# Stick-breaking attention heads two at a time on the halves of the array, softplus in one VectorE instruction

## The edit

The units are paired: one unit of an even head with the same unit of the next head, 16 pairs in all. For each group of columns the two heads' logits products follow one another, one on rows 0 to 63 and one on rows 64 to 127 of the array; likewise the two value products, one on each half of the array's columns. The mask's product with the identity comes right behind the logits, before the logarithms, and not behind the sums. ScalarE takes |z| from PSUM, exp(-|z|) and ln(1 + ...), and VectorE makes softplus max(z, 0) + ln(...) in one instruction that reads PSUM; the matrices of ones and of the triangle carry the minus sign. The copy to the high part and the copy of the heads' output move from ScalarE to VectorE, the latter once for two heads. The sums run two pairs behind the logits, the values three pairs.

```diff
-B_LAG = 4
+N_BU = 4 * BH
+N_BP = N_BU // 2
+B_LAG = 2
+PROBS = 4
+
+
+def b_at(idx):
+
+    return 2 * (idx // 8) + idx % 2, idx % 8 // 2
...
+        prob = at("prob", [P, PROBS, 512], F32, region + 8 * T * 4)
...
+            def b_add(idx, lhs, rhs, rows, o, n):
+                return nc.tensor.matmul(ps[0:rows, idx % 6, o:o + n], lhs, rhs, start=False, stop=True,
+                                        skip_group_check=True)
+
+            def b_logits(first):
+
+                pair = (first, first + 1)
+                for g, (kind, kt, o, n) in enumerate(GROUPS[b_at(first)[1]]):
+                    for idx in pair:
+                        qk(b_at(idx)[0], kind, kt, ps[0:K_ROWS[kt], idx % 6, o:o + n], g == 0)
+                for idx in pair:
+                    u = b_at(idx)[1]
+                    if u == 0:
+                        mm = b_add(idx, ident_r[0:80, 0:80], negm_r[0:80, 0:80], 80, 256, 80)
+                    else:
+                        for _, kt, o, n in GROUPS[u]:
+                            nm, m0 = (P - 16, 16) if kt == 0 else (P, 0)
+                            mm = b_add(idx, ident_r[:], negm_r[:, m0:m0 + nm], P, o, nm)
+                    mm.then_inc(b_z, 1)
...
+            def b_values(first):
+
+
+                pair = (first, first + 1)
+                u = b_at(first)[1]
+                pe.wait_ge(b_prob, first + 2)
+                if first == 0:
                     pe.wait_ge(vt_taken, 12)
+                if u == 0 and first >= 8:
+                    pe.wait_ge(b_out, first // 8)
+                for g, (kind, kt, o, n) in enumerate(GROUPS[u]):
                     rows = K_ROWS[kt]
+                    for idx in pair:
+                        h = b_at(idx)[0]
+                        r, vc = 64 * (h % 2), 512 + 64 * h
+                        if kind == "s":
+                            v = v_cache[:, 1, kt, 64 * h:64 * h + 64] if kt < 4 else vs4[0:80, vc:vc + 64]
+                            dst, start = ps[r:r + 64, 7, 0:64], kt == 0
+                        else:
+                            v = v_nat[0:rows, kt, vc:vc + 64]
+                            dst, start = ps[r:r + 64, 6, Q_FROM[kt]:512], kt == 4
+                        mm = nc.tensor.matmul(dst, v, prob[0:rows, idx % PROBS, o:o + n], start=start, stop=True,
+                                              skip_group_check=True)
+                        if g == len(GROUPS[u]) - 1:
+                            mm.then_inc(b_av, 1)
...
+            for j in range(N_BP + B_LAG + 1):
+                if 0 <= j - B_LAG < N_BP:
+                    for idx in (2 * (j - B_LAG), 2 * (j - B_LAG) + 1):
+                        b_sums(idx)
+                if j < N_BP:
+                    if j == 0:
                         pe.wait_ge(caches_in, 48)
                         pe.wait_ge(samples_copied, 4)
                         pe.wait_ge(free_qkv, 2 + 2 * N_QKV)
+                    if j == 1:
                         pe.wait_ge(free_qkv, 4 + 2 * N_QKV)
+                    if j == 2:
                         pe.wait_ge(rope_step, 8)
+                    if j >= 3:
+                        pe.wait_ge(b_prob, 2 * j - 4)
+                    b_logits(2 * j)
+                if j == N_BP + B_LAG:
                     a_scores(0, (0,))
+                if j > B_LAG:
+                    b_values(2 * (j - B_LAG - 1))
...
-                    nc.scalar.copy(ones_r[:], ones)
-                    nc.scalar.copy(tri_r[:], tri)
+                    nc.scalar.mul(ones_r[:], ones, -1.0)
+                    nc.scalar.mul(tri_r[:], tri, -1.0)
...
+            for j in range(N_BP + B_LAG):
+                if j >= B_LAG:
+                    for idx in (2 * (j - B_LAG), 2 * (j - B_LAG) + 1):
+                        act.wait_ge(b_cum, idx + 1)
+                        if idx >= PROBS:
+                            act.wait_ge(b_av, idx - PROBS + 1)
+                        for rows, o, n in UNITS[b_at(idx)[1]]:
+                            e = nc.scalar.activation(prob[0:rows, idx % PROBS, o:o + n], ps[0:rows, idx % 6, o:o + n],
+                                                     ACT.Exp)
+                        e.then_inc(b_prob, 1)
+                if j >= N_BP:
+                    continue
+                pair = (2 * j, 2 * j + 1)
+                units = UNITS[j % 4]
+                for idx in pair:
+                    act.wait_ge(b_z, idx + 1)
+                    if idx >= 4:
+                        act.wait_ge(b_lo, idx - 3)
+                    for rows, o, n in units:
+                        e = nc.scalar.activation(t_abs[idx % 4][0:rows, o:o + n], ps[0:rows, idx % 6, o:o + n], ACT.Abs)
+                    e.then_inc(b_abs, 1)
+                for idx in pair:
+                    act.wait_ge(b_abs, idx + 1)
+                    for rows, o, n in units:
+                        t = t_abs[idx % 4][0:rows, o:o + n]
+                        e = nc.scalar.activation(t, t, ACT.Exp, scale=-1.0)
                     e.then_inc(b_exp, 1)
+                for idx in pair:
+                    act.wait_ge(b_exp, idx + 1)
+                    for rows, o, n in units:
+                        t = t_abs[idx % 4][0:rows, o:o + n]
                         e = nc.scalar.activation(t, t, ACT.Ln, bias=1.0)
                     e.then_inc(b_ln, 1)
...
+            def softplus(idx):
                 dve.wait_ge(b_ln, idx + 1)
+                for rows, o, n in UNITS[b_at(idx)[1]]:
+                    t = t_abs[idx % 4][0:rows, o:o + n]
+                    last = nc.vector.scalar_tensor_tensor(t, ps[0:rows, idx % 6, o:o + n], 0.0, t, ALU.max, ADD)
+                last.then_inc(b_soft, 1)
+
+            def log_parts(idx, rows, o, n):
+                h, u = b_at(idx)
+                return (t_abs[idx % 4][0:rows, o:o + n],
+                        *(lg[u][0:rows, (h // 2) % LOG_BUFS[u], h % 2, o:o + n] for lg in (log_hi, log_lo)))
+
+            def log_high(idx):
+                u, c = b_at(idx)[1], idx // 8
+                dve.wait_ge(b_soft, idx + 1)
+                if c >= LOG_BUFS[u]:
+                    dve.wait_ge(b_cum, 8 * (c + 1 - LOG_BUFS[u]))
+                for rows, o, n in UNITS[u]:
+                    t, hi, _ = log_parts(idx, rows, o, n)
+                    last = nc.vector.tensor_copy(hi, t)
+                last.then_inc(b_hi, 1)
+
+            def log_low(idx):
                 dve.wait_ge(b_hi, idx + 1)
+                for rows, o, n in UNITS[b_at(idx)[1]]:
+                    t, hi, lo = log_parts(idx, rows, o, n)
+                    last = TT(lo, t, hi.bitcast(F32), SUB)
                 last.then_inc(b_lo, 1)
 
+            def b_taken(c):
+                dve.wait_ge(b_av, 8 * c + 8)
+                nc.vector.tensor_copy(qkv[:, 20 + c, N_META:KP], ps[:, 6, :])
+                nc.vector.tensor_copy(qkv[:, 20 + c, KP:T], ps[:, 7, 0:64]).then_inc(b_out, 1)
+
+            for j in range(N_BP):
+                if j >= 6 and j % 4 == 2:
+                    b_taken(j // 4 - 1)
+                for part in (softplus, log_high, log_low):
+                    for idx in (2 * j, 2 * j + 1):
+                        part(idx)
+            b_taken(BH // 2 - 1)
```

More of the change, by code:

```diff
@@ L142 @@
 Q_FROM = [0, 112, 240, 368, 496]
-P_OFF = [0, 512, 912, 1184, 1584]
-S_OFF = [1328, 1392, 1456, 1520, 1600]
-B_COLS = 1664
+P_AT = [(3, 0), (2, 0), (1, 0), (1, 272), (0, 256)]
+S_AT = [0, 64, 128, 192, 272]
 UNITS = [
[L149 to L152, removed]
-]
-B_LAG = 4
+    [(128, 0, 256), (80, 256, 80)],
+    [(128, 0, 416)],
+    [(128, 0, 400)],
+    [(128, 0, 512)],
+]
+U_COLS = [336, 416, 400, 512]
+LOG_BUFS = [2, 1, 1, 1]
+N_BU = 4 * BH
[4 more added lines that the diff above has]
+    return 2 * (idx // 8) + idx % 2, idx % 8 // 2
 NA = 5 * AH
@@ L163 @@
 GROUPS = [
-    [("s", kt, S_OFF[kt] - 1328, 64) for kt in range(4)] + [("p", 4, 256, 16), ("s", 4, 272, 64)],
+    [("s", kt, S_AT[kt], 64) for kt in range(4)] + [("p", 4, 256, 16), ("s", 4, 272, 64)],
     [("p", 3, 272, 144), ("p", 2, 0, 272)],
@@ L247, in bass_hybrid_step @@
         off = m0_off
[L248 to L258, removed]
+        log_hi, log_lo = [], []
+        for u in range(4):
+            for part, name in ((log_hi, "log_hi"), (log_lo, "log_lo")):
+                part.append(at(f"{name}{u}", [P, LOG_BUFS[u], 2, U_COLS[u]], F32R, off))
+                off += LOG_BUFS[u] * 2 * U_COLS[u] * 4
+        w_hi1_off = raw_off + 3 * KC * P * 4
+        t_abs = [at(f"t_abs{k}", [P, 512], F32, o)
+                 for k, o in enumerate((off, off + 2048, w_hi1_off, w_hi1_off + 2048))]
+        assert off + 4096 <= region
+        prob = at("prob", [P, PROBS, 512], F32, region + 8 * T * 4)
         p_a = at("p_a", [P, 4, T], F32, region + 48 * T)
@@ L367, in bass_hybrid_step @@
         lam_step, lam_exp = sem("lam_step"), sem("lam_exp")
-        b_z, b_abs, b_exp, b_ln, b_log = sem("b_z"), sem("b_abs"), sem("b_exp"), sem("b_ln"), sem("b_log")
```

(97 more changed lines are left out.)

## The program it belongs to

```python
def stick_block(q, k, v, q_pos, k_pos, k_valid):
    z = jnp.einsum('bqhd,bkhd->bhqk', q, k).astype(jnp.float32) * (HEAD_DIM ** -0.5)
    mask = (k_pos[None, :] < q_pos[:, None]) & k_valid[None, :]
    log_1m = jnp.where(mask, jax.nn.log_sigmoid(-z), 0.0)
    after = lax.cumsum(log_1m, axis=3, reverse=True) - log_1m
    a = jnp.where(mask, jnp.exp(jax.nn.log_sigmoid(z) + after), 0.0)
    return jnp.einsum('bhqk,bkhd->bqhd', a.astype(v.dtype), v)
...
    a_out = sweep_query_blocks(lambda qb, qp: diff_attn_block(qb, akp, avp, qp, pos_pad, valid, lam), aqp, pos_pad)[:, :t]
    b_out = sweep_query_blocks(lambda qb, qp: stick_block(qb, bkp, bvp, qp, pos_pad, valid), bqp, pos_pad)[:, :t]
    h = finish_layer(h, a_out, b_out, a_g, b_g, w_o, g_ffn, w_pq, sub_keys, u, v, lam_init)
```

## The kernel as it stood

| what | before |
|---|---|
| time, median of 3 runs | 1848.34 us (1847.51 to 1858.36) |
| span of the profiled execution | 1846.6 us |
| TensorE busy (PE) | 1770.0 us, 96% |
| VectorE busy (DVE) | 1432.9 us, 78% |
| ScalarE busy (ACT) | 779.6 us, 42% |
| GpSimd busy (POOL) | 649.9 us, 35% |
| PE's share of the chain that ended last | 76% |

### Its profile

How to read it: one execution, slowest core, us unless ns; L and a number is a source line. 1 busy time by engine, 2 the same in 40 slices (tenths; PEclk the granted TensorE clock), 3 DMA queues, 4 the chain that set the end, 5 groups by cost and what they waited for, 6 DMA issues and landing times.

```text
span 1846.6 us, 26358 instructions
## 1 busy us (share of the span) xinstructions
PE 1770.0 (96%) x9675; PEld 1511.6 (82%) x9675; DVE 1432.9 (78%) x2750; ACT 779.6 (42%) x1555; POOL 649.9 (35%) x409
## 2 busy tenths in 40 slices
PE   6999999889999999999999999988999999999997
PEld 6999776559999899999999999987667676666764
DVE  4433676664678888999999999868787787788797
ACT  4112566553444433433778887522222222222222
POOL 1100000000000045555222355556565666475572
PEclk9999799789999999999999999999999999999999
DMA  6233100002222599999888899999999999999996
GB/s 220 69 133 122 45 1 1 1 1 84 69 81 77 168 357 361 356 355 349 285 273 282 295 375 362 378 400 343 375 396 390 403 389 388 401 382 392 401 388 212
DMA packets 153599, 478.22 MB, mean 259 GB/s; under 512 B 14896, under 2 KB 53808, under 8 KB 149888
## 3 DMA queue, kind: packets, MB, share of 16 engines
q1 hardware_dynamic: 96112, 264.62, 39.0%
q0 software_dynamic: 56928, 208.28, 30.6%
q10 hardware_dynamic: 432, 3.64, 0.5%
HBM read 419.47 MB, written 56.75 MB: 258 GB/s over the span
## 4 chain that ended last, share of the span: by engine, by line
PE 76%; DVE 16%; DMA 3%; ACT 2%; issue 2%; SPq 0%; POOL 0%; ACTq 0%; DVEq 0%
PE ps L1003 21%; PE ps L981 17%; PE ps L633 10%; PE ps L1012 8%; PE ps L918 5%; PE ps L969 3%; DVE ring L1737 3%; PE ps L723 3%; DVE w_lo L1339 3%; PE ps L714 2%; PE ps L766 2%; DVE hot L1718 1%; DMA raw<-w_tiles 1%; DMA g_in<-gates_scattered 1%; PE ps L845 1%
## 5 line engine op out<-in xcount | busy, mean ns | idle before, releaser
L981 PE MATMUL ps<-md_hi,w_hi 128*128 128x384 f32 x1024 | 357.3, 349 | 21.0 <-DVE w_lo L1339 20.8
L981 PE MATMUL ps<-md_hi,w_lo 128*128 128x384 f32 x1024 | 344.9, 337 | 0.0
L981 PE MATMUL ps<-md_lo,w_hi 128*128 128x384 f32 x1024 | 344.9, 337 | 0.0
L613 POOL DMA_INDIRECT ring<-u_rows,idx_a x128 | 199.2, 1556 | 364.5 <-DVE dots L1737 251.0
L613 POOL DMA_INDIRECT ring<-v_rows,idx_a x128 | 221.8, 1733 | 139.8 <-DVE acc L1747 109.2
L1339 DVE TENSOR_TENSOR w_lo<-raw,w_hi 128x1024 fp32r<-128x1024 f32 x176 | 215.2, 1223 | 60.7 <-ACT w_hi L1265 40.4
L1737 DVE CUSTOM_DVE_ANT_0 ring<-ring,x_n 128x1024 f32<-128x1024 f32 x192 | 229.9, 1222 | 9.5 <-DMA ring<-u_rows,idx_b 7.7
L1747 DVE SCALAR_TENSOR_TENSOR acc<-ring,actg,acc 128x1024 f32<-128x1024 f32 x188 | 234.6, 1281 | 0.0
L981 PEld LDWEIGHTS ps<-md_hi,w_hi 128*128 128x128 f32 x1024 | 193.8, 189 | 28.5 <-DVE w_lo L1339 27.5
L1003 PE MATMUL ps<-w_hi,p_hi 128*128 128x512 f32 x576 | 192.9, 416 | 7.3 <-DVE w_lo L1805 7.1
L981 PEld LDWEIGHTS ps<-md_lo,w_hi 128*128 128x128 f32 x1024 | 194.1, 190 | 0.0
(11 more groups left out here) (265 smaller groups left out, 3263.2 us busy)
## 6 DMA issues: line engine op xcount, KB each, us to landing
raw<-w_tiles SPq DMA_DIRECT2D x176, 512.0 KB, 5.8
v_buf<-v_rows SPq DMA_DIRECT2D x128, 512.0 KB, 10.8
gates_scattered<-g_st SPq DMA_DIRECT2D x24, 1024.0 KB, 6.5
g_in<-gates_scattered SPq DMA_DIRECT2D x32, 768.0 KB, 15.3
activated<-act_st SPq DMA_DIRECT2D x112, 192.0 KB, 4.5
act_in<-activated SPq DMA_DIRECT2D x28, 768.0 KB, 12.1
kv_t<-qkv ACTq DMA_DIRECT2D x3, 1184.0 KB, 4.6
xh<-x_t SPq DMA_DIRECT2D x8, 296.0 KB, 6.2
```

The source lines that it names most:

```text
L613: pool.indirect_dma_start(ring[slot][:], None, u_rows if table == "u" else v_rows, bass.IndirectOffsetOnAxis(ap=idx, axis=0)).then_inc(gat ...
L981: mm = nc.tensor.matmul(ps[:, slot, 0:ND], w[:, slot, kc, :], x[:, kc, :], start=(kc == 0 and j == 0), stop=(kc == KC - 1 and j == 2))
```

## A guess before measuring

TensorE was taken to bound the stick-breaking stage; 30 us from halved logits and values, less 3 us for the logarithm chain and 6 to 7 us for idle time and half clock, left about 20 us: 1828 us, range 1817 to 1842.

## Measured

Run time went down by 1.2%.

The changed kernel takes 1832.95 us (median of 6 runs, 1821.92 to 1836.86), the kernel before 1849.47 us beside it (6 runs, 1847.51 to 1861.2): a ratio of 0.9875 with a 95% interval of 0.9841 to 0.9908, so faster by 0.9 to 1.6%; the medians lie 16.5 us apart. (Medians are of all runs; the ratios compare undisturbed runs alone and are not the quotients of the medians. In the experiments the kernel before ran beside the others too: 1853.88 us, 13 runs, beside the first four, and 1851.42 us, 13 runs, beside the last two.) The execution profiled after took 1836.86 us, the slowest of the six; the one before 1848.34 us. The pair of traces therefore shows a smaller gain than the ratio, 1846.6 - 1835.1 = 11.5 us of span.

What follows compares the result with a forecast made beforehand.

Steps and rivals of the forecast that it cites:

- logits and values halve: Stick-breaking stage on TensorE: two heads' products run at once, saving some 7.4 of 27.7 us, 30 us over eight heads.
- The stages follow one another: After the stick-breaking stage: what it saves, about 20 us, reaches the kernel's end.
- The other side: Stick-breaking stage: TensorE's gaps hold the half clock throughout, 162 us, ending near 1890 us; slower by over 1%: chance 0.05.

Runs made afterwards that it cites:

- second set of runs: The changed kernel run once more with no edit, against the kernel before: 1826.60 us (4 runs), ratio 0.9861; its profiled execution took 1817.5 us.

## Looking back

### Why the prediction was right

The forecast was 1828 us (1817 to 1842), faster by about 20 us; measured were 1832.95 us beside 1849.47, a ratio of 0.9875 (0.9841 to 0.9908), and in a second set of runs 1826.60 us beside 1853.88, 0.9861 (0.9832 to 0.989). The medians lie 16.5 and 27.3 us apart. The main cause is that the logits and the value products of two heads run at the same time on the two halves of the array: two heads take 20.24 us of TensorE in place of 27.68, 29.8 us over eight heads. With the two heads' products kept apart and all else as changed, two heads took 28.37 us at the full clock, and the kernel was slower than before, ratio 1.0109 (1.0066 to 1.0151), with 92 us of half clock (a granted TensorE clock of 0.50) in its trace.

- *TensorE sets the pace of the stage, logits and values halve, 30 us in all.* Right, to the size. It rested on two places of the kernel before where products on different parts of the array already stood side by side and took 1.26 and 1.19 us for two, where one alone took 1.12. The Trainium skill's "TensorEngine Tiling (Array Packing)", section "Key Properties", says that tiles operate independently and can load weights and multiply in parallel; the trace agrees, for float32 and for both kinds of halves: 0.87 us for one 400-column logits product on 64 rows and 0.87 for two, 1.00 us and 1.01 for the values on 64 columns.
- *A pair of units, a quarter of two heads' work, costs 5.1 us of TensorE.* Right: 20.24 / 4 = 5.06 us.
- *The chain of ten instructions on ScalarE and VectorE that makes a pair's logarithms takes 6 us, just as long as TensorE leaves it, and costs 0.2 us a pair, 3 us in all.* Too careful: at the full clock TensorE goes on without a break, and waits only at the end, 2.0 us before the last sums. The chain took 5.84 us for a pair of 512-column units and 4.8 to 5.0 us for the other three pairs. One reason is the copy to the high part, which takes 419 ns for 512 columns on VectorE and not 0.6 us. The Trainium skill's "VectorE: DVE Perf Modes", section "The perf-mode tier table (the rule you actually need)", gives a float32 copy within SBUF twice the rate of an operation on two tensors; the trace agrees: from 256 to 512 columns the copy grows by 419 - 281 = 138 ns, the subtraction by 686 - 415 = 271.
- *VectorE, relieved from 10.7 to some 7 us per head, does not take the lead.* Right, at 6.0 us (23.72 of 40 us busy, 10.12 us per head); but the relief was not what made the gain. With the new softplus but the two heads' products apart, two heads took 28.37 us at the full clock, before 27.68. With two more passes per unit on VectorE, 38.70 us busy of 40, the kernel kept its ratio, 0.9859 (0.9829 to 0.989).
- *TensorE idles some 5 us before the first sums, the half clock stays or lengthens, and both give back 6 to 7 us.* The idle time was 3.05 us, and the rest varies from one execution to the next. With the 3 us of the step above 9 to 10 us were to go back; 7.8 went (29.8 - 22) where the half clock lasted 30.7 us, and 0.9 (29.8 - 28.9) where it lasted 13.7, shorter than the 20.5 us of the kernel before. That it was one number, and that the half clock could only lengthen, was the step that failed; the runs of both sets spread from 1817.5 to 1836.86 us. With this wait filled by products that nothing reads, the half clock was gone from the stage, the time 1811.67 us and the spread 2.3 us (1810.43 to 1812.7).
- *The stages follow one another, so the gain reaches the end.* Right: the first expert product starts 19.0 us and ends 19.4 us earlier in the first pair of traces. The second one took 7.2 us longer there, 574.1 us against 566.9, and 568.7 us in the second execution: one execution's, not a cost of the change; what made it is open.
- *The other side: the half clock through the whole stage, near 1890 us.* It did not come with the change; a long half clock came with the products of the two heads kept apart: 92 us of half clock in a stage of 155 us, and a median of 1883 us.

Open is what starts and ends the half clock. Filling the wait took it away from the changed kernel. In the kernel before the same filling left the time as it was, ratio 1.0002 (0.9979 to 1.0026), but there another wait, of 2.75 us, came 4 us later, and the half clock with it. With the products apart and the wait filled the half clock came although TensorE had not waited, so a wait is not all that brings it. Not tried was the pairing with the old softplus.

### What to carry to other kernels

Products that use only half of the array's rows or columns are worth pairing, on opposite halves and one right behind the other; whether they run together can be read ahead of the change, wherever a trace already has two such neighbours: compare their joint time with that of one alone. With the mask's product and a value product between the two logits products the gain was gone (28.37 us for two heads and not 20.24). After a change that shortens a stage, read the granted clock where the stage fills: here work put into three microseconds of idle TensorE took 15 us off (1826.60 to 1811.67 us), beside 27 us by the change (1853.88 to 1826.60 us). And look whether a wait that was filled comes back further on.

### What the runs showed of the hardware that was not expected

- Two products on opposite halves cost no more than one, to 0.01 us, in float32, for row halves (0.87 and 0.87 us for 400 columns) as for column halves (1.01 and 1.00 us for 512).
- The half clock can hold while TensorE is busy without a break: 40 of 40 us busy at a granted clock of 0.50 with the two heads' products apart, and 10.00 of 10 us at 0.50, twice, with them paired. It can also come so: with the products apart and the wait filled, the clock had fallen by 202.6 us, and TensorE had been busy in every microsecond from 193 us on.
- 24 products of 128 columns, 2.84 us in all, in a wait of 3 us took 15 us off the kernel with the pairs (1826.60 to 1811.67 us); 22 in a wait of 2.70 us took nothing off the kernel before (ratio 1.0002, 0.9979 to 1.0026), where a wait of 2.75 us followed at 204.33 us and the half clock at 204.4 us.
